# Hybrid attention and linear-attention block on 8 cores: drains of own and halo keys and values, chunk sums, last weight splits and bias rows in another order

## The chip, the cores and the metric

The kernel runs on the 8 cores of one Trainium2 chip as one program, each core with its own inputs and no exchange between cores. The time is the device time of the slowest core in microseconds, as the median of several runs. The profile is one execution.

## The reference, cut to what matters

Each row of x goes through an RMS norm and one combined projection. One half of its columns feeds causal attention with 8 heads of 64, 2 key/value heads, a window of 128 rows, a bias by distance and a sink per head. The other half feeds a gated linear attention with 4 heads (keys 64, values 128), whose state runs over all rows before. Both are gated, concatenated, projected and added to x, and a last norm follows.

```python
def hybrid_layer(x, norm_gain, w_in, w_gate_up, b_gate, rel_bias, sinks, gla_norm_gain, w_out):
    h = rmsnorm(x, norm_gain)
    q_a, k_a, v_a, z_a, q_g, k_g, v_g, z_g, r_g = jnp.split(h @ w_in, idx, axis=-1)
    attn = sliding_window_attention(q_a, k_a, v_a, sinks, rel_bias) * jax.nn.silu(z_a)
    gk = jax.nn.log_sigmoid(r_g @ w_gate_up + b_gate) / 16.0
    o = gla_chunked(q_g, k_g, v_g, gk)      # chunks of 64; state <- exp(b_last) * state + k_to_end^T v
    gla = rmsnorm(o, gla_norm_gain) * jax.nn.silu(z_g)
    return x + jnp.concatenate([attn, gla], axis=-1) @ w_out

def reference(x, ...):                      # x is (1, 2048, 1024), one layer
    return rmsnorm(hybrid_layer(x, ...), final_norm_gain)
```

## The kernel before

Each core owns 256 rows (tiles 0 and 1) and computes their output alone. For the state of the linear attention it needs all earlier rows, so it runs over up to 14 earlier tiles in reverse order, in pairs (TURNS: 1, 2, 3, 4, 5, 6, 0, 7; pair 0 is the own one). In each turn TensorE computes keys and gate ranks of a pair (keys_gates), the gates (r_transposes, gates), transposes of the summed decays (decay_transposes) and adds the weighted keys times x to four PSUM banks m_bank (state_product). This is the prefix; prefix_done waits for its last product. Tile 2 is also the halo: the 128 rows just before the own ones, whose keys and values the window needs.

All matmuls are done with numbers split in two: a rounded part (hi) and the rest (lo). ScalarE makes hi (split_hi, L455, and others), VectorE makes lo (split_lo, L465, and others). Three of four products of the parts are added up (SPLIT).

Weights come in groups: G_KVQG (own keys, values and linear-attention queries), G_V, G_Q (attention queries), G_ZA and G_ZG (gates), G_OUT0 and G_OUT1. Each group has four pieces of 512 KB with two kt slices each, loaded by load_w (issue at L509) into w_raw, which holds two pieces. So load_w waits for w_lo, the count of slices whose lo is done, of the piece two before. All loads are issued by SyncE, in the order of its program, on one queue. The bias rows are loaded by load_bias (L553): 1 MB, gathered in 1 KB runs from a small table line_dram, and load_bias(P, ...) fetches half of them again later. They lie where prefix buffers were, hence prefix_done ahead of them. GpSimd adds a penalty to them (L691), and VectorE's bias_max (L1315) needs that.

PSUM banks for projections are acc[0] and acc[1], in the order ACC_ORDER: kvqg0, kvqg1, v0, q0, q1, v1, za0, ... A use waits until the one two before it is drained. So queries(1), which fills q1, waits for the eviction of v0 (scaled_out, L1005) on ScalarE, and v0 for that of kvqg0. Own keys and values are drained by kv_out(1) and kv_out(2) on VectorE, the halo's by kv_out(0) (L1131, L1132, L1135), out of g_bank.

Every engine runs its own program in order, and the order is written out by hand; semaphores tie them. Around the change they are, with the names and lines that the steps touch:

- ScalarE, turn q: key_decays(q-1), log_gate(0) in the last turn, weight splits, xt and x splits, ranks_hi(q), log_gate(q); own_keys_scale (L775) at the end of the last turn but one. Behind the turns: splits of G_V, key_decays(7), own_decays_exp (L807, L809, L811), split_hi of all of G_Q, prefix_done, four copies mt_s (L1011), split_hi of ZA 0 and 1, two k2t (L1015, L1018), the eviction of v0 (L1005), ZA 2 and 3, queries_hi(0) (L928), ZA 4 and 5, queries_hi(1), ZA 6 and 7.
- VectorE, turn q: weighted_keys(q-1) (L1173, L1180, L1184), log_sigmoid(0), ranks_lo, own_scan in the last turn, x_part_hi (L1114), x_part_lo (L1118), log_sigmoid(q) (L1144), decay_scan(q) (L1155). Behind the turns: four splits of G_V, weighted_keys(7), own_decays (L1191 to L1197), then G_Q's splits with the three kv_out between them, the lo parts of mt_s, k2t and ZA.
- TensorE: state_product(6, ..) with r_transposes(7) and gates(7) between, kvqg1 with decay_transposes(7), halo_keys_values, state_product(7, ..), v0, the key transposes (L1642), queries(0) and queries(1) (L1720), v1 with scores(0, 0) (L1737) in it, scores(0, 4). decay_transposes is L1574, state_product L1589, project L1610.
- SyncE: the loads, G_Q, ZA 0 and 2, then the bias rows, ZA 4 and 6, G_ZG 0, 2, 4, bias rows again, and so on.

Of the kernel before, what the change touches and what calls it, by code (L numbers as in the profile page):

```python
# [30 lines left out]
KT = D // P  # L31
OWN = S // NCORES
PAIR = 2 * P
PAIRS = S // PAIR
# [26 lines left out]
HALF = KT // 2  # L61

G_KR, G_KVQG, G_V, G_Q, G_ZA, G_ZG, G_OUT0, G_OUT1 = range(8)
# [81 lines left out]
def hybrid_block(nc, xt_first, xt, x, consts, up, w_kr, w_groups, final_norm_gain, out):  # L145
# [3 lines left out]
    with ExitStack() as ctx:  # L149
# [278 lines left out]
        def wait_w_loaded(eng, g, kt):  # L428
            n = w_piece(g, kt)
            if g == G_KR and kt >= HALF:  # L430
                eng.wait_ge(wkr_loaded[n - 2], 16)
            else:
                eng.wait_ge(w_loaded[n % 2], 16 * (n // 2 + (1 if n < 2 else 0)))
# [15 lines left out]
        def split_hi(act, g, kts):  # L449

            if 0 in kts:
                w_free(act, g)
            for kt in kts:
                wait_w_loaded(act, g, kt)
                nc.scalar.activation(w_home(g)[:, 0, kt, :], w_raw_at(g, kt), ACT.Copy,  # L455
                                     scale=w_gain(g, kt)).then_inc(w_hi, 1)
# [15 lines left out]
        PIECES = [[], [], [], W_EARLY[0:2], W_EARLY[2:3], W_EARLY[3:4], W_EARLY[4:6], W_EARLY[6:8]]  # L472
# [4 lines left out]
        with nc.Block() as block:  # L477
            @block.sync
            def _(sp):
# [22 lines left out]
                def load_w(g, kt):  # L502
                    n = w_piece(g, kt)
                    if g == G_KR:
                        dst = w_raw[:, n, :, 0:KR] if n < 2 else x_raw[:, n - 2, 0:2 * KR].rearrange("p (k c) -> p k c", k=2)
                        sp.dma_start(dst, w_kr[n]).then_inc(w_loaded[n] if n < 2 else wkr_loaded[n - 2], 16)
                        return
                    sp.wait_ge(w_lo, 2 * n - 2 if n >= 6 else split_count(G_KR, 2 * (n - 4) + 1))
                    sp.dma_start(w_raw[:, n % 2], w_groups[g - 1, kt // 2]).then_inc(w_loaded[n % 2], 16)  # L509
# [34 lines left out]
                        sp.dma_start(line_dram.ap(), line[:]).then_inc(line_stored, 16)  # L544
                for kt in range(0, KT, 2):
                    load_w(G_Q, kt)
                load_w(G_ZA, 0)
                load_w(G_ZA, 2)
                sp.wait_ge(line_stored, 16)
                prefix_done(sp)  # L550

# [3 lines left out]
                      .then_inc(loaded, 16)  # L555

                load_bias(0, bias_loaded)
                load_w(G_ZA, 4)
                load_w(G_ZA, 6)
                load_w(G_ZG, 0)  # L560
                load_w(G_ZG, 2)
                load_w(G_ZG, 4)
# [170 lines left out]
            def _(act):  # L733
# [35 lines left out]
                def own_keys_scale():  # L769

                    act.wait_ge(rstd_ready, squared(1))
                    act.wait_ge(kr_moved, 2)
                    act.wait_ge(r_ready, ranked(1))
                    for t in range(2):
                        nc.scalar.activation(kg_own[:, t, 0:GKW], kg_own[:, t, 0:GKW], ACT.Copy,  # L775
                                             scale=rstd[:, t:t + 1]).then_inc(own_scaled, 1)
# [8 lines left out]
                def log_gate(q):  # L785

                    n = turn(q)
                    act.wait_ge(gate_filled, n + 1)
                    if n >= 1:
                        act.wait_ge(ls_ready, n)  # L790
                    nc.scalar.activation(l_abs[:], g_bank[:, :], ACT.Abs).then_inc(l_ready, 1)  # L791
                    act.wait_ge(l_ready, 3 * n + 1)
                    nc.scalar.activation(l_abs[:], l_abs[:], ACT.Exp, scale=-1.0).then_inc(l_ready, 1)
                    act.wait_ge(l_ready, 3 * n + 2)
                    nc.scalar.activation(l_abs[:], l_abs[:], ACT.Ln, bias=1.0).then_inc(l_ready, 1)
# [8 lines left out]
                def own_decays_exp():  # L804

                    act.wait_ge(fsum_ready, 2)
                    nc.scalar.activation(fexp[:], fsum[:], ACT.Exp, scale=1.0 / GATE_NORM).then_inc(fexp_ready, 1)  # L807
                    act.wait_ge(b_mid, 1)
                    nc.scalar.activation(e_up[:].rearrange("p j t i -> p j (t i)"), b_own[:, :, 0:PAIR], ACT.Exp,  # L809
                                         scale=1.0 / GATE_NORM)  # L810
                    nc.scalar.activation(e_dn[:].rearrange("p j t i -> p j (t i)"), b_own[:, :, 0:PAIR], ACT.Exp,  # L811
                                         scale=-1.0 / GATE_NORM).then_inc(decay_ready, 1)
# [35 lines left out]
                for q in range(2, PAIRS):  # L848
                    key_decays(q - 1)
                    if q == PAIRS - 1:  # L850
                        log_gate(0)
                    for g, kt in PIECES[q][0:1] if q == PAIRS - 1 else PIECES[q]:
                        split_hi(act, g, range(kt, kt + 2))
                    if 2 < q < PAIRS - 1:
                        square_x(2 * q + 2)
                    if 2 * q + 4 < STEPS:
                        xt_part_hi(2 * q + 4)
                    ranks_hi(q)
                    if q + 1 < PAIRS:
                        keys_out(2 * q + 2)  # L860
                    log_gate(q)
                    if q == 2:
                        square_x(6)
                    elif q + 1 < PAIRS:
                        square_x(2 * q + 3)
                    if 2 * q + 5 < STEPS:
                        xt_part_hi(2 * q + 5)
                    x_part_hi(2 * q + 1)
                    if q + 1 < PAIRS:
                        keys_out(2 * q + 3)  # L870
                    if q == 2:
                        square_x(7)
                    if q in OWN_SQUARES:
                        square_x(OWN_SQUARES.index(q))
                    if q == PAIRS - 2:
                        ranks_hi(0)
                        own_keys_scale()
                for g, kt in PIECES[PAIRS - 1][1:2]:
                    split_hi(act, g, range(kt, kt + 2))
                key_decays(PAIRS - 1)  # L880
                own_decays_exp()


                def tp_hi(use, dst, done):
# [120 lines left out]
                    nc.scalar.activation(dst, acc[b][:, :], ACT.Copy, scale=scale[:, t:t + 1])\  # L1005
                        .then_inc(acc_drained[b], 1)

                split_hi(act, G_Q, range(KT))
                prefix_done(act)
                for b in range(4):  # L1010
                    nc.scalar.activation(mt_s[:, 0, 2 * b:2 * b + 2, :],  # L1011
# [62 lines left out]
            def _(dve):  # L1074
# [41 lines left out]
                def x_part_lo(i):  # L1116
                    dve.wait_ge(x_hi[i % 2], i // 2)
                    nc.vector.tensor_tensor(x_s[:, i % 2, 1, :], x_raw[:, i % 4, :], x_s[:, i % 2, 0, :].bitcast(F32),  # L1118
                                            ALU.subtract).then_inc(x_lo, 1)
# [18 lines left out]
                def log_sigmoid(q):  # L1138

                    n = turn(q)  # L1140
                    dve.wait_ge(l_ready, 3 * n + 3)
                    if n >= 1:
                        dve.wait_ge(scanned, n)
                    nc.vector.scalar_tensor_tensor(out=ls[:, :, 0:PAIR],  # L1144
                                                   in0=g_bank[:, :].rearrange("p (j u) -> p j u", j=2), scalar=0.0,
                                                   in1=l_abs[:].rearrange("p (j u) -> p j u", j=2), op0=ALU.min,
                                                   op1=ALU.subtract).then_inc(ls_ready, 1)
# [90 lines left out]
                for q in range(2, PAIRS):  # L1238
                    weighted_keys(q - 1)
                    if q == PAIRS - 1:  # L1240
                        log_sigmoid(0)
                        ranks_lo(q)
                        own_scan()
                    else:
                        for g, kt in PIECES[q]:
                            split_lo(dve, g, range(kt, kt + 2))
                        ranks_lo(q)
                    if 2 * q + 4 < STEPS:
                        xt_part_lo(2 * q + 4)
                    x_part_hi(2 * q)  # L1250
                    x_part_lo(2 * q)
                    log_sigmoid(q)
                    decay_scan(q)
                    if 2 * q + 5 < STEPS:
                        xt_part_lo(2 * q + 5)
                    x_part_lo(2 * q + 1)
                    if q < PAIRS - 1:
                        decay_carry(q)
                    if q == PAIRS - 2:
                        ranks_lo(0)  # L1260
                for g, kt in PIECES[PAIRS - 1]:
                    split_lo(dve, g, range(kt, kt + 2))
                weighted_keys(PAIRS - 1)
                own_decays()


                def split_hi_dve(g, kts):
# [177 lines left out]
                                            mt_s[:, 0, 2 * b:2 * b + 2, :].bitcast(F32), ALU.subtract).then_inc(mt_lo, 1)  # L1445

                split_lo(dve, G_Q, range(2))
                kv_out(1)
                split_lo(dve, G_Q, range(2, HALF))
                kv_out(2)  # L1450
                split_lo(dve, G_Q, range(HALF, KT))
                kv_out(0)
                prefix_done(dve)
                for b in range(4):
                    mt_part_lo(b)
# [514 lines left out]
```

## Time and profile before

| | us |
|---|---|
| median of 3 runs | 232.36 (232.33 to 232.66) |
| the profiled execution's own time | 230.79 |
| its longest span, core 7 | 228.2 |
| spans of the cores 0 to 7 | 224.6, 228.0, 227.9, 224.8, 228.1, 225.1, 225.6, 228.2 |
| busy on core 7: TensorE, VectorE, ScalarE, GpSimd | 212.0, 164.6, 145.5, 65.5 |
| mean granted clock of TensorE, cores 0 to 7 | 0.985 to 0.998 |

The span runs from the first to the last instruction of a core; the time has some 2.6 us around it. Rows of a timeline give start, duration, engine, line, operation, what it writes and reads, and how many instructions stand in the row; the bracket says how long the engine sat idle before it and what released it. TensorE is busy for 93% of the span. An engine whose row has no bracket had no gap worth telling. Rows of a window of SyncE give when a transfer was issued; when it landed is seen by the wait of the engine that used it.

### The profile page before, as it was taken

Reading aid. Unit: us, or ns where it says so; the run is one execution under the profiler, and the core shown is the slowest. Engines: PE = TensorE matmul, PEld = TensorE weight load, DVE = VectorE, ACT = ScalarE, POOL = GpSimd, SP = SyncE. Lnnn points to the kernel's source line nnn. Section 1 sums busy time; section 2 is a strip of 40 time slices with the busy share of each in tenths; the row PEclk is TensorE's granted clock in tenths of the full one; section 3 lists DMA queues with packets and bytes.
Section 4 is the critical chain, followed back from the end, with each engine's and each line's share of the span. In section 5 each row is a group of like instructions: output and inputs, shape, how many; then the busy total and the mean of one; then the engine's idle time right before and its main releaser. Section 6 shows DMA issues by size and latency. Waiting matters only on the chain.

```text
span 228.1 us, 4899 instructions; the slowest of 8 cores (224.6 to 228.2 us)
## 1 busy us (share of the span) xinstructions
PE 212.0 (93%) x1452; PEld 192.3 (84%) x1452; DVE 164.6 (72%) x291; ACT 145.5 (64%) x297; POOL 65.5 (29%) x103
## 2 busy tenths in 40 slices
PE   3699998999999999999899879999999999999990
PEld 3589998999999999979799679989867867888890
DVE  5665884899969799764987493499896757846532
ACT  2668573797958698736715583449659994873421
POOL 4002715075765359540000000500020235250110
PEclk9999999999999999999999979999999999999997
DMA  4999999549799443500053569453632503564022
GB/s 79 281 324 329 346 328 316 172 142 269 231 240 307 124 149 105 187 0 3 0 171 96 164 149 174 171 182 107 179 103 83 180 6 91 165 224 170 0 92 92
DMA packets 13161, 37.24 MB, mean 163 GB/s; under 512 B 1352, under 2 KB 4304, under 8 KB 13136
## 3 DMA queue, kind: packets, MB, share of 16 engines
q1 hardware_dynamic: 12992, 36.74, 52.4%
q8 instruction: 12, 0.20, 0.4%
q10 hardware_dynamic: 144, 0.20, 0.2%
q14 instruction: 13, 0.11, 0.2%
HBM read 35.87 MB, written 1.06 MB: 162 GB/s over the span
## 4 chain that ended last, share of the span: by engine, by line
PE 79%; DVE 6%; DMA 5%; issue 4%; ACT 3%; SPq 1%; POOLq 0%; POOL 0%; DVEq 0%; ACTq 0%
PE acc L1610 21%; PE acc L1540 15%; PE m_bank L1589 14%; PE m_bank L1540 5%; PE acc L1720 5%; DMA w_raw<-w_kr 3%; PE m_bank L1654 2%; DMA w_raw<-w_groups 2%; PE m_bank L1637 2%; DVE w_slot L465 2%; PE m_bank L1737 2%; PE sfx L1756 2%; PE sfx L1574 2%; PE sfx L1785 1%; PE acc L1785 1%
## 5 line engine op out<-in xcount | busy, mean ns | idle before, releaser
L1610 PE MATMUL acc<-w_slot,xt_own 128*128 128x512 f32 x192 | 47.7, 398 | 0.0
L1589 PE MATMUL m_bank<-kw_s,x_s 128*128 128x256 f32 x336 | 44.0, 285 | 1.3 <-DVE kw_s L1184 1.3
L1589 PEld LDWEIGHTS m_bank<-kw_s,x_s 128*128 128x128 f32 x336 | 41.5, 191 | 1.8 <-issue 1.6
L1610 PEld LDWEIGHTS acc<-w_slot,xt_own 128*128 128x128 f32 x192 | 35.0, 188 | 8.0 <-issue 0.8
L465 DVE SCALAR_TENSOR_TENSOR w_slot<-w_raw,const,w_slot 128x512 fp32r<-128x512 f32 x48 | 34.8, 770 | 9.5 <-ACT w_slot L455 9.4
L455 ACT ACTIVATE w_slot<-w_raw,const 128x512 fp32r<-128x512 f32 x46 | 30.3, 716 | 14.0 <-DMA w_raw<-w_groups 14.0
L1540 PE MATMUL acc<-wkr,xt_s 128*128 128x272 f32 x240 | 32.3, 290 | 0.0
L1540 PEld LDWEIGHTS acc<-wkr,xt_s 128*128 128x128 f32 x240 | 30.6, 188 | 0.2
L1098 DVE TENSOR_TENSOR xt_s<-xt_raw,xt_s 128x1024 fp32r<-128x1024 f32 x13 | 15.8, 1218 | 3.4 <-ACT xt_s L741 3.1
L1118 DVE TENSOR_TENSOR x_s<-x_raw,x_s 128x1024 fp32r<-128x1024 f32 x14 | 17.2, 1226 | 0.8
L610 POOL TENSOR_SCALAR ms<-ss 128x1 f32<-128x1 f32 x16 | 4.6, 290 | 43.5 <-ACT junk L759 43.1
L1610 PE MATMUL acc<-w_slot,mix_t 128*128 128x512 f32 x72 | 17.1, 396 | 0.0
L628 POOL TENSOR_SCALAR r_s<-kx,rstd 128x48 f32<-128x48 f32 x14 | 16.3, 1164 | 2.1 <-ACT kx L767 2.1
L613 POOL TENSOR_TENSOR rstd<-ms,neg_half 128x1 f32<-128x1 f32 x16 | 15.6, 973 | 2.7 <-POOL ms L610 0.5
L1610 PEld LDWEIGHTS acc<-w_slot,mix_t 128*128 128x128 f32 x72 | 13.5, 188 | 3.1
L691 POOL TENSOR_SCALAR bias<-bias,const 128x1024 f32<-128x1024 f32 x1 | 2.9, 2862 | 44.9 <-DMA bias<-bias_lines 44.9
L759 ACT ACTIVATE junk<-x_raw 128x1024 bf16<-128x1024 f32 x14 | 14.7, 1049 | 0.9 <-DMA x_raw<-x 0.7
L741 ACT ACTIVATE xt_s<-xt_raw 128x1024 fp32r<-128x1024 f32 x12 | 12.6, 1052 | 1.3 <-DMA xt_raw<-xt 1.3
L1720 PE MATMUL acc<-xt_own,w_slot 128*128 128x256 f32 x96 | 12.7, 296 | 0.0
L1720 PEld LDWEIGHTS acc<-xt_own,w_slot 128*128 128x128 f32 x96 | 12.5, 206 | 0.0
L791 ACT ACTIVATE l_abs<-g_bank 128x512 f32<-128x512 f32 x8 | 4.8, 599 | 9.4 <-PE g_bank L1562 9.4
L669 POOL TENSOR_TENSOR gate_s<-z_s,rden 128x512 f32<-128x512 f32 x2 | 2.2, 1106 | 26.2 <-ACT z_s L940 26.2
(197 smaller groups left out, 366.4 us busy)
## 6 DMA issues: line engine op xcount, KB each, us to landing
w_raw<-w_groups SPq DMA_DIRECT2D x28, 512.0 KB, 4.1
xt_raw<-xt SPq DMA_DIRECT2D x14, 512.0 KB, 8.9
x_raw<-x SPq DMA_DIRECT2D x14, 512.0 KB, 5.4
xt_raw<-xt_first SPq DMA_DIRECT2D x4, 256.0 KB, 6.2
x_own<-x SPq DMA_DIRECT2D x2, 512.0 KB, 7.9
bias<-bias_lines SPq DMA_DIRECT2D x1, 1024.0 KB, 12.0
y_flat<-x SPq DMA_DIRECT2D x1, 1024.0 KB, 8.9
out<-probs_t SPq DMA_DIRECT2D x2, 320.0 KB, 2.3
```

Of the source, the lines that this page charges most:

```text
L455: nc.scalar.activation(w_home(g)[:, 0, kt, :], w_raw_at(g, kt), ACT.Copy, scale=w_gain(g, kt)).then_inc(w_hi, 1)
L465: nc.vector.scalar_tensor_tensor(out=w_home(g)[:, 1, kt, :], in0=w_raw_at(g, kt), scalar=w_gain(g, kt), in1=w_home(g)[:, 0, kt, :].bitcast ...
L613: nc.gpsimd.tensor_tensor(rstd[:, cols], ms[:, cols], neg_half[:, 0:1], ALU.pow)\
L628: nc.gpsimd.tensor_scalar(r_s[:, turn(q) % 2, s, :].rearrange("p (b c) -> p b c", c=32)[:, 0:3, 0:GR], kr_home(i)[:, GKW:KR].unsqueeze(1). ...
L741: nc.scalar.activation(xt_split(i)[:, 0], xt_raw[:, i % XTB], ACT.Copy).then_inc(xt_hi, 1)
L759: nc.scalar.activation(junk[:], src, ACT.Square, accum_out=ss[:, i:i + 1]).then_inc(ss_ready, 1)
L1098: nc.vector.tensor_tensor(xt_split(i)[:, 1], xt_raw[:, i % XTB], xt_split(i)[:, 0].bitcast(F32), ALU.subtract).then_inc(xt_lo, 1)
L1118: nc.vector.tensor_tensor(x_s[:, i % 2, 1, :], x_raw[:, i % 4, :], x_s[:, i % 2, 0, :].bitcast(F32), ALU.subtract).then_inc(x_lo, 1)
L1540: last = nc.tensor.matmul(dst, src[:, a, kt, :], wkr[:, w, kt, :], start=(kt == 0 and n == 0), stop=(kt == KT - 1 and n == 2))
L1589: last = nc.tensor.matmul(m_bank[kt // 2][:, kt % 2 * GKW:kt % 2 * GKW + GKW], x_s[:, s, a, kt * P:(kt + 1) * P], kw_s[:, w, s, :], start= ...
L1610: last = nc.tensor.matmul(acc[b][:, :], src, w_home(g)[:, w, kt, :], start=(kt == 0 and n == 0), stop=(kt == KT - 1 and n == 2))
L1720: last = nc.tensor.matmul(acc[acc_no(use) % 2][:, c * 2 * P:(c + 1) * 2 * P], w_home(G_Q)[:, w, kt, first:first + P], xt_own[:, :, a, kt, ...
```

## The change

On SyncE the bias rows are issued right behind the last piece of G_Q, so that ZA pieces 0 and 2 come behind them instead of ahead. On ScalarE own_keys_scale moves from the end of the last turn but one into the last turn, behind key_decays(6), and own_decays_exp moves from ahead of G_Q's splits into their middle. On VectorE kv_out(1) moves into the last turn, ahead of log_sigmoid(0); x_part_lo(14) goes behind decay_scan(7); of G_V's last four splits two are put behind weighted_keys(7); kv_out(2) and kv_out(0) follow them, ahead of G_Q's splits; own_decays goes behind the first two of these. No instruction is added or taken away.

```diff
@@ -544,8 +544,6 @@
                         sp.dma_start(line_dram.ap(), line[:]).then_inc(line_stored, 16)
                 for kt in range(0, KT, 2):
                     load_w(G_Q, kt)
-                load_w(G_ZA, 0)
-                load_w(G_ZA, 2)
                 sp.wait_ge(line_stored, 16)
                 prefix_done(sp)
 
@@ -555,8 +553,8 @@
                       .then_inc(loaded, 16)
 
                 load_bias(0, bias_loaded)
-                load_w(G_ZA, 4)
-                load_w(G_ZA, 6)
+                for kt in range(0, KT, 2):
+                    load_w(G_ZA, kt)
                 load_w(G_ZG, 0)
                 load_w(G_ZG, 2)
                 load_w(G_ZG, 4)
@@ -848,6 +846,7 @@
                 for q in range(2, PAIRS):
                     key_decays(q - 1)
                     if q == PAIRS - 1:
+                        own_keys_scale()
                         log_gate(0)
                     for g, kt in PIECES[q][0:1] if q == PAIRS - 1 else PIECES[q]:
                         split_hi(act, g, range(kt, kt + 2))
@@ -874,11 +873,9 @@
                         square_x(OWN_SQUARES.index(q))
                     if q == PAIRS - 2:
                         ranks_hi(0)
-                        own_keys_scale()
                 for g, kt in PIECES[PAIRS - 1][1:2]:
                     split_hi(act, g, range(kt, kt + 2))
                 key_decays(PAIRS - 1)
-                own_decays_exp()
 
 
                 def tp_hi(use, dst, done):
@@ -1005,7 +1002,9 @@
                     nc.scalar.activation(dst, acc[b][:, :], ACT.Copy, scale=scale[:, t:t + 1])\
                         .then_inc(acc_drained[b], 1)
 
-                split_hi(act, G_Q, range(KT))
+                split_hi(act, G_Q, range(HALF))
+                own_decays_exp()
+                split_hi(act, G_Q, range(HALF, KT))
                 prefix_done(act)
                 for b in range(4):
                     nc.scalar.activation(mt_s[:, 0, 2 * b:2 * b + 2, :],
@@ -1238,6 +1237,7 @@
                 for q in range(2, PAIRS):
                     weighted_keys(q - 1)
                     if q == PAIRS - 1:
+                        kv_out(1)
                         log_sigmoid(0)
                         ranks_lo(q)
                         own_scan()
@@ -1248,9 +1248,12 @@
                     if 2 * q + 4 < STEPS:
                         xt_part_lo(2 * q + 4)
                     x_part_hi(2 * q)
-                    x_part_lo(2 * q)
+                    if q < PAIRS - 1:
+                        x_part_lo(2 * q)
                     log_sigmoid(q)
                     decay_scan(q)
+                    if q == PAIRS - 1:
+                        x_part_lo(2 * q)
                     if 2 * q + 5 < STEPS:
                         xt_part_lo(2 * q + 5)
                     x_part_lo(2 * q + 1)
@@ -1258,10 +1261,13 @@
                         decay_carry(q)
                     if q == PAIRS - 2:
                         ranks_lo(0)
-                for g, kt in PIECES[PAIRS - 1]:
+                for g, kt in PIECES[PAIRS - 1][0:1]:
                     split_lo(dve, g, range(kt, kt + 2))
                 weighted_keys(PAIRS - 1)
-                own_decays()
+                for g, kt in PIECES[PAIRS - 1][1:2]:
+                    split_lo(dve, g, range(kt, kt + 2))
+                kv_out(2)
+                kv_out(0)
 
 
                 def split_hi_dve(g, kts):
@@ -1445,11 +1451,8 @@
                                             mt_s[:, 0, 2 * b:2 * b + 2, :].bitcast(F32), ALU.subtract).then_inc(mt_lo, 1)
 
                 split_lo(dve, G_Q, range(2))
-                kv_out(1)
-                split_lo(dve, G_Q, range(2, HALF))
-                kv_out(2)
-                split_lo(dve, G_Q, range(HALF, KT))
-                kv_out(0)
+                own_decays()
+                split_lo(dve, G_Q, range(2, KT))
                 prefix_done(dve)
                 for b in range(4):
                     mt_part_lo(b)
```

## Rows read from the trace of the kernel before

**Rows 1.** which core ends last; us of span, mean granted clock

```profile
core 7: 228.2 us, clock 0.992
```

**Rows 2.** TensorE's timeline of core 7: start, duration, line, operation, gap before

```profile
103.85 3.11 PE L1589 MATMUL m_bank<-kw_s,x_s 128*128 128x256 f32 x24 [0.56 <-DVE kw_s L1184]
...
106.80 0.40 PE L1553 MATMUL g_bank<-ident,r_s 128*128 128x128 f32 x2
...
113.87 0.63 PE L1574 MATMUL sfx<-ident,since 128*128 128x128 f32 x4 [0.71 <-DVE since L1155]
...
132.66 0.63 PE L1642 MATMUL sfx<-ident,k_s 128*128 128x128 f32 x4 [1.21 <-DVE va L1135]
...
133.26 11.76 PE L1720 MATMUL acc<-xt_own,w_slot 128*128 128x256 f32 x96
...
152.37 1.37 PE L1737 MATMUL m_bank<-k2t,q2t 128*128 128x256 f32 x8 [0.82 <-DVE probs L1315]
```

**Rows 3.** TensorE's timeline of core 1, the same place

```profile
132.65 0.63 PE L1642 MATMUL sfx<-ident,k_s 128*128 128x128 f32 x4 [2.40 <-DVE va L1135]
...
133.26 13.26 PE L1720 MATMUL acc<-xt_own,w_slot 128*128 128x256 f32 x96
```

**Rows 4.** window of core 1: busy per engine, then PEclk, DMA share, GB/s

```profile
133.00:137.00 4.00, 4.00 (x23) 4.00 (x22) 3.94 (x7) 2.51 (x6) 0.00 (x0) 0.57 0.75 180
```

**Rows 5.** ScalarE's timeline of core 7

```profile
127.02 1.34 ACT L455 ACTIVATE w_slot<-w_raw,const 128x512 fp32r<-128x512 f32 x2 [3.31 <-DMA w_raw<-w_groups]
129.41 1.34 ACT L455 ACTIVATE w_slot<-w_raw,const 128x512 fp32r<-128x512 f32 x2 [1.05 <-DMA w_raw<-w_groups]
...
132.76 1.34 ACT L455 ACTIVATE w_slot<-w_raw,const 128x512 fp32r<-128x512 f32 x2
...
134.75 0.69 ACT L1005 ACTIVATE vb<-acc,rstd 128x512 f32<-128x512 f32 x1
...
145.93 1.34 ACT L455 ACTIVATE w_slot<-w_raw,const 128x512 fp32r<-128x512 f32 x2 [5.36 <-DMA w_raw<-w_groups]
```

**Rows 6.** SyncE's DMA issues of core 7, timelines of short windows

```profile
125.82 0.33 SPq L509 DMA_DIRECT2D w_raw<-w_groups  x1
129.33 0.33 SPq L509 DMA_DIRECT2D w_raw<-w_groups  x1
131.72 0.33 SPq L509 DMA_DIRECT2D w_raw<-w_groups  x1
132.20 0.39 SPq L553 DMA_DIRECT2D bias<-bias_lines  x1
...
136.08 0.34 SPq L509 DMA_DIRECT2D w_raw<-w_groups  x1
```

**Rows 7.** SyncE's issue of the bias rows on core 0

```profile
130.34 0.39 SPq L553 DMA_DIRECT2D bias<-bias_lines  x1
```

**Rows 8.** ScalarE on core 0, the first weight piece behind the bias rows

```profile
141.77 1.34 ACT L455 ACTIVATE w_slot<-w_raw,const 128x512 fp32r<-128x512 f32 x2 [3.07 <-DMA w_raw<-w_groups]
```

**Rows 9.** VectorE's timeline of core 7

```profile
105.94 0.69 DVE L1144 SCALAR_TENSOR_TENSOR ls<-g_bank,l_abs 128x512 f32<-128x512 f32 x1 [2.01 <-ACT l_abs L795]
...
110.20 1.23 DVE L1118 TENSOR_TENSOR x_s<-x_raw,x_s 128x1024 fp32r<-128x1024 f32 x1
111.45 0.69 DVE L1144 SCALAR_TENSOR_TENSOR ls<-g_bank,l_abs 128x512 f32<-128x512 f32 x1
...
114.65 2.74 DVE L465 SCALAR_TENSOR_TENSOR w_slot<-w_raw,const,w_slot 128x512 fp32r<-128x512 f32 x4
...
119.58 0.42 DVE L1197 TENSOR_TENSOR b_own<-b_own,bl 128x256 f32<-128x256 f32 x1
...
123.30 0.48 DVE L1131 TENSOR_SCALAR qg<-acc,rq 128x256 f32<-128x256 f32 x1
...
131.96 0.34 DVE L1135 TENSOR_SCALAR va<-g_bank,rstd 128x128 f32<-128x128 f32 x1
```

**Rows 10.** the page's line of GB/s in 40 slices of the span

```profile
GB/s 79 281 324 329 346 328 316 172 142 269 231 240 307 124 149 105 187 0 3 0 171 96 164 149 174 171 182 107 179 103 83 180 6 91 165 224 170 0 92 92
```

## The prediction, made before the changed kernel was built or run

> **What bounds the kernel now.** I read the list of cores first: core 7 ends last, with a span of 228.2 us [rows 1]. The chain of waits and the timeline of TensorE agree on it: from 110 us on TensorE runs almost without a gap, so only what opens or closes a gap on TensorE moves the end. Four gaps of core 7 lie near the change [rows 2]: 0.56 us before the state product at 103.85 (for weighted keys), 0.71 before the decay transposes at 113.87 (for the scan), 1.21 before the key transposes at 132.66 (for the halo values, L1135), and 0.82 before the second scores at 152.37 (for the bias addition, L1315). On core 1 the third gap is 2.40 us, and the 96 query matmuls behind it take 13.26 us, against 11.76 on core 7 [rows 2, 3]; over 133 to 137 us the mean granted clock of core 1 was 0.57 [rows 4], a stretch at 1.2 GHz instead of 2.4. So a gap of 2.4 us was followed by a loss of 1.5 us in clock, one of 1.2 us by none.
>
> Then I read ScalarE and SyncE's DMA issues over 115 to 150 us, since the change also moves a 1 MB transfer. What the reader is to see: ScalarE waits 5.36 us, until 145.93, for a weight piece issued at 136.08, behind the bias rows issued at 132.20 [rows 5, 6]. A piece issued with nothing of that size ahead, at 125.82, was used at 129.41, 3.6 us later [rows 5, 6]. So a weight piece behind the bias rows lands 13.7 us after their issue (145.93 - 132.20), and on core 0, the lighter case, 11.4 us (141.77 - 130.34) [rows 7, 8].
>
> **Keys, own scale, own values.** own_keys_scale goes behind key_decays(6) on ScalarE, so the weighted keys come up to 0.7 us sooner, and the gap of 0.56 can close. But r_transposes(7) wait for log_sigmoid(0), which does not move: it ends at 105.94 + 0.69 = 106.63, and they start at 106.80 [rows 2, 9]. What is won ahead of them is waited off in front of them. Bounds 0 and -0.56; I take 0. kv_out(1) in front of log_sigmoid(0) costs VectorE three operations of at most 0.48 us, under 1.3 in all, in a stretch of 2.01 us in which it waits for the logarithm [rows 9]. It costs nothing; without that cover it would be 1.3 us.
>
> x_part_lo(14) ends at 110.20 + 1.23 = 111.43 and log_sigmoid(7) starts right behind it at 111.45 [rows 9], while the logarithm was there near 111.3 (0.2 for the hop). Moved behind the scan it lets the decay transposes come **0.16 us** sooner, out of a gap of 0.71. Next in line is the logarithm itself, hence no more.
>
> **VectorE up to the bias rows.** That x_part_lo puts the first V piece, which started at 114.65, about 0.95 later (1.12 less 0.16) [rows 9]. The four operations took 2.74 us, and weighted keys with own_decays ran from 117.39 to 120.00, 2.6 us, of which 1.9 were keys [rows 9]. Now: V4, V5 to 117.0, keys to 118.9 (TensorE wants them at 119.8), V6, V7 to 120.2, and with that the issue of Q piece 2 moves from 117.5 to 120.2. kv_out(2) and kv_out(0) end near 122.2: the halo values are there 10 us before 131.96 + 0.34 [rows 9]. The **1.21 us gap is gone**. Q0, Q1 and own_decays end near 124.4; the exponentials of the decays (1.5 us) fall between landings and are needed at 158. Q piece 2 lands at 120.2 + 3.6 = 123.8. As the piece that landed at 127.02 let the next be issued at 129.33, 2.3 later [rows 5, 6], Q piece 6 is issued at 126.1, before at 125.82 [rows 6]. TensorE needs it near 136. No cost in any of this.
>
> **The bias rows.** The prefix is done near 125.6, so they are issued 0.5 behind Q piece 6, as 132.20 stands behind 131.72 [rows 6]: at **126.6**, 5.6 us sooner. But on SyncE's queue the G_ZA pieces 0 and 2, which had been in front, are now behind them. ZA piece 0 is issued near 129.3 as before, when its buffer is free [rows 6], and travels behind 1 MB. It lands at 126.6 + 11.4 = **138.0** (core 0's pace) to 126.6 + 13.7 = **140.3** (core 7's), and no longer by 132.76 [rows 5]. Queued behind that wait on ScalarE, in order: split_hi of ZA 0 and 1, both k2t, the eviction of v0 (scaled_out), ZA 2 and 3, queries_hi(0). And queries(1) on TensorE write v0's bank and wait for that eviction. From the split's start to the eviction's end it is 134.75 + 0.69 - 132.76 = 2.7 us [rows 5]; with 0.3 for the hop, queries(1) start at **141.0 to 143.3**. They could start at 139.14 - 1.21 - 0.16 = 137.8 (139.14 is 133.26 plus half of 11.76 [rows 2]). That is a stall of **3.2 to 5.5 us** in place of one of 1.2.
>
> Behind it, the gap of 0.82 at 152.37 goes [rows 2], since the bias rows are there and VectorE reaches bias_max sooner relative to TensorE; the later pieces of G_ZA and G_ZG are late by less than TensorE is. And the clock: 3.2 to 5.5 us is above the 2.40 of core 1, so I take its loss, **1.5 us**. The bounds are 0, and 3.0 (twice core 1's), as no longer stall of this kind is in the trace.
>
> **Sum for core 7,** by the start of queries(1) against 139.14: +1.9 (light) or +4.2 (heavy); less 0.8 for the gap at 152.37; plus 1.5 for the clock: **+2.6 to +4.9**. The gains of 0.16 and 1.21 are in it. The slowest of eight cores sets the time, so I take a value above the low end, +3.6. The profiled execution took 230.79 us, 2.6 more than its slowest span; it would be 234.4. The median of the runs, 232.36, is 1.57 above it, and I keep that distance: **236.0 us**, +1.5%.
>
> The Trainium skill, "DMA: Bandwidth & Descriptors", section "Anatomy of one DMA — SWDGE (gpsimd) path", fits a DMA by about 2.0 us plus bytes over 436 GB/s. An estimate from it for the bias rows and the piece behind them (1.5 MB) is 5.6 us; by it there is no stall and the first rival's time stands. The trace speaks against it here, with 11.4 and 13.7 us for the same 1.5 MB; the fit is for another issuing path.
>
> **Rivals.** (1) *The bias rows are out of the way in time, and the change is faster.* Place: the landing of ZA piece 0. There is no stall if it lands by 137.8 - 3.0 = 134.8, that is within 8.2 us of the bias issue. For it: at the 346 GB/s of a full slice [rows 10] 1 MB needs 3.0 us and a piece 1.5, so behind Q piece 6 (landed 129.7) ZA piece 0 would be there at 134.2; and there would be no wait either if the queue didn't keep its order. Against it: both paces seen for these rows. Time: 228.2 - 0.16 - 1.21 - 0.82 = 226.0 on core 7, core 1 lower still (2.40 and 1.5 less), so 232.36 - 2.2 = 230.2 us. Chance 0.16. (2) *The gains pay for the stall.* A landing between 134.8 and 137, a stall of 1 to 2 us and no loss of clock: 231.9 to 232.8 us. Chance 0.06. (3) *The stall costs more:* the clock stays low twice as long, or the delayed ZA pieces open a second gap ahead of za0: 1.5 to 3 us more, 237.5 to 239. Chance 0.05. (4) *The halo wait isn't removed,* because kv_out(0) still ends behind something late. With the stall it adds nothing, as queries(1) are held by the eviction anyway; so it has no time and no chance of its own.
>
> **How the numbers follow.** The forecast with the stall has 0.73 at 236.0; its own range is 233.5 (the low end without a loss of clock) to 238.6 (the high end with about twice the loss). The range for 8 in 10 takes in the second rival too: 232.0 to 238.6. A measurement of this kernel can tell about 0.2%, 0.46 us, from no change. Slower is the forecast and rival 3, 0.78; same is rival 2, 0.06; faster is rival 1, 0.16.
>
> **What would show it.** Right: bias rows issued near 126.6; on ScalarE a wait of 5 to 7 us for w_raw ahead of L455, ending at 138 to 140; on TensorE a gap of 3 us or more in the middle of the L1720 group, released by the eviction of v0 (L1005), and a granted clock near 0.5 behind it; no gap ahead of L1642, none at L1737. Wrong: ZA piece 0 there by 135 and L1720 as one block of 11.76 us, which is rival 1. If the gap is there and the clock stays at 1.0, the third term falls, and the time is near 234.5.

## The result and the profile after

The changed kernel takes 236.74 us (median, 235.12 to 237.23), the kernel before 232.35 beside it: ratio 1.0183, 95% interval 1.0123 to 1.0242. It is slower by 4.4 us. The forecast was 236.0.

The page of the changed kernel, its busy line and its chain, first. It is that of core 5, the slowest in this execution; the page of before is that of core 7. TensorE's busy time is 213.2 us against 212.0, in a span 6.5 us longer. In the chain, the share of TensorE fell from 79% to 68% of the span, and that of DMA rose from 5% to 14%:

```profile
span 234.7 us, 4899 instructions; the slowest of 8 cores (226.9 to 234.7 us)
...
PE 213.2 (91%) x1452; PEld 193.3 (82%) x1452; DVE 164.7 (70%) x291; ACT 145.8 (62%) x297; POOL 66.6 (28%) x103
...
PE 68%; DMA 14%; DVE 5%; issue 4%; ACT 4%; POOL 2%; SPq 1%; POOLq 0%; ACTq 0%; DVEq 0%
```

TensorE's timeline of core 7, the core of [rows 2] (start, duration, line, operation, gap before and its releaser; L1556 is the r transposes, L1577 the decay transposes, L1645 the key transposes, L1723 the queries, L1740 the scores):

```profile
107.10 0.41 PE L1556 MATMUL g_bank<-ident,r_s 128*128 128x128 f32 x2 [0.43 <-DVE ls L1143]
...
114.03 0.63 PE L1577 MATMUL sfx<-ident,since 128*128 128x128 f32 x4 [0.55 <-DVE since L1154]
...
131.46 0.60 PE L1645 MATMUL sfx<-ident,k_s 128*128 128x128 f32 x4
...
132.03 5.99 PE L1723 MATMUL acc<-xt_own,w_slot 128*128 128x256 f32 x48
144.12 7.89 PE L1723 MATMUL acc<-xt_own,w_slot 128*128 128x256 f32 x48 [6.10 <-ACT vb L1002]
...
158.37 1.11 PE L1740 MATMUL m_bank<-k2t,q2t 128*128 128x256 f32 x8
```

The halo gap (1.21 and, on core 1, 2.40 us in [rows 2, 3]) and the gap of 0.82 at the second scores are gone. In their place stands one gap of 6.10 us in the middle of the queries, ended by the eviction of v0. The 48 matmuls behind it take 7.89 us instead of 5.99. That is the clock, here in windows of core 7. The third number from the end is the mean granted clock; at 0.50 TensorE runs at 1.2 GHz instead of 2.4:

```profile
144.00:146.00 2.00, 1.89 (x9) 1.92 (x10) 1.78 (x4) 1.97 (x4) 0.00 (x0) 0.50 0.75 231
146.00:148.00 2.00, 2.00 (x11) 2.00 (x11) 1.68 (x3) 1.39 (x3) 0.00 (x0) 0.50 0.56 121
148.00:150.00 2.00, 2.00 (x17) 2.00 (x17) 1.12 (x2) 0.12 (x1) 0.00 (x0) 0.88 0.43 172
```

SyncE's issues of core 7, in order Q piece 6, bias rows, ZA piece 0 (compare [rows 6]; ZA piece 0 was issued at 129.33 before, so it is not issued later now, it only lands later):

```profile
126.55 0.33 SPq L509 DMA_DIRECT2D w_raw<-w_groups  x1
127.03 0.39 SPq L551 DMA_DIRECT2D bias<-bias_lines  x1
129.37 0.33 SPq L509 DMA_DIRECT2D w_raw<-w_groups  x1
```

ScalarE on core 7 (compare [rows 5]): it splits Q piece 6, copies mt_s (not shown), waits 6.55 us for ZA piece 0 and then goes through both k2t to the eviction:

```profile
131.36 1.34 ACT L455 ACTIVATE w_slot<-w_raw,const 128x512 fp32r<-128x512 f32 x2 [2.97 <-DMA w_raw<-w_groups]
...
141.20 1.33 ACT L455 ACTIVATE w_slot<-w_raw,const 128x512 fp32r<-128x512 f32 x2 [6.55 <-DMA w_raw<-w_groups]
142.44 0.57 ACT L1014 ACTIVATE k2t<-sfx 128x512 fp32r<-128x512 f32 x1
142.92 0.37 ACT L1017 ACTIVATE k2t<-g_bank 128x256 fp32r<-128x256 f32 x1
143.18 0.69 ACT L1002 ACTIVATE vb<-acc,rstd 128x512 f32<-128x512 f32 x1
```

ZA piece 0 lands 14.2 us after the issue of the bias rows (141.20 - 127.03). The bias rows themselves took what they took before: GpSimd's addition to them starts at 138.25 on this core, 11.2 us after their issue (143.47 and 11.3 before).

Q piece 6, issued 0.48 us ahead of the bias rows, is late as well on half of the cores: 4.8 to 5.6 us from issue to use on cores 0, 3, 5 and 7, 3.6 to 3.9 on the others. The same four cores have the longer gaps in the queries, 5.1 to 6.6 us against 2.8 to 4.0. Why these four isn't known.

### The profile page after: what moved, and what is told of

The parts are those of the page before. It is cut to its first block, busy times and chain, and to the rows that moved or that the text cites. A ratio compares the mean times of both kernels' runs of the same rounds, so it can differ in the third digit from the quotient of the medians.

```text
span 234.7 us, 4899 instructions; the slowest of 8 cores (226.9 to 234.7 us)
## 1 busy us (share of the span) xinstructions
PE 213.2 (91%) x1452; PEld 193.3 (82%) x1452; DVE 164.7 (70%) x291; ACT 145.8 (62%) x297; POOL 66.6 (28%) x103
## 4 chain that ended last, share of the span: by engine, by line
PE 68%; DMA 14%; DVE 5%; issue 4%; ACT 4%; POOL 2%; SPq 1%; POOLq 0%; ACTq 0%; DVEq 0%
PE acc L1613 21%; PE m_bank L1592 13%; PE acc L1543 12%; DMA w_raw<-w_groups 6%; DMA up_raw<-up 5%; PE acc L1723 4%; PE m_bank L1657 2%; DMA xt_raw<-xt_first 2%; DVE w_slot L465 2%; PE m_bank L1640 2%; PE m_bank L1740 2%; PE sfx L1759 2%; PE sfx L1577 1%; PE sfx L1788 1%; PE acc L1788 1%
## 5 line engine op out<-in xcount | busy, mean ns | idle before, releaser
L465 DVE SCALAR_TENSOR_TENSOR w_slot<-w_raw,const,w_slot 128x512 fp32r<-128x512 f32 x48 | 34.9, 771 | 13.9 <-ACT w_slot L455 13.8
L1723 PE MATMUL acc<-xt_own,w_slot 128*128 128x256 f32 x96 | 14.2, 317 | 6.3 <-ACT vb L1002 6.3
L1723 PEld LDWEIGHTS acc<-xt_own,w_slot 128*128 128x128 f32 x96 | 13.9, 226 | 6.4 <-issue 6.4
## 6 DMA issues: line engine op xcount, KB each, us to landing
bias<-bias_lines SPq DMA_DIRECT2D x1, 1024.0 KB, 11.6
```

The lines of the kernel that those rows point to most:

```text
L465: nc.vector.scalar_tensor_tensor(out=w_home(g)[:, 1, kt, :], in0=w_raw_at(g, kt), scalar=w_gain(g, kt), in1=w_home(g)[:, 0, kt, :].bitcast ...
L1723: last = nc.tensor.matmul(acc[acc_no(use) % 2][:, c * 2 * P:(c + 1) * 2 * P], w_home(G_Q)[:, w, kt, first:first + P], xt_own[:, :, a, kt, ...
```

## The experiments

All ratios are to the kernel before on the same chip; e1 to e4 ran on one chip, e5 to e8 on another, and its median was 231.3 us on both. Two theories stood at the start. Mine: the bias rows, moved ahead of ZA piece 0, delay that piece, ScalarE's order carries the delay to the eviction of v0, and TensorE waits. The rival: the moved drains and splits themselves are late for something. A third came up on the way: the place in the queue is not what matters, the size of the transfer is.

**e1: the change without the early bias rows.**

```diff
                 for kt in range(0, KT, 2):
                     load_w(G_Q, kt)
+                load_w(G_ZA, 0)
+                load_w(G_ZA, 2)
                 sp.wait_ge(line_stored, 16)
                 prefix_done(sp)
...
                 load_bias(0, bias_loaded)
-                for kt in range(0, KT, 2):
-                    load_w(G_ZA, kt)
+                load_w(G_ZA, 4)
+                load_w(G_ZA, 6)
```

> The changed kernel with SyncE's order alone put back: ZA pieces 0 and 2 ahead of the bias rows. Theory (the bias rows hold ZA piece 0, ScalarE waits for it, and with it the eviction of v0 that queries(1) need): no gap inside the query matmuls, no loss of clock, no gap ahead of the key transposes; but the bias rows are late again, so a gap of 1 to 2 us ahead of the second scores takes over most of what the halo wait gave on the cores with slow transfers. About 231.6 us, 230.2 to 232.4. Rival (the moved drains and splits themselves delay TensorE): 235 us or more, with the gap still there.

Measured: 1.0030 (0.9999 to 1.0062), the time of before. The queries are one block, without a halo gap ahead, and the gap is at the second scores. TensorE of core 7, where that gap is largest:

```profile
131.25 11.75 PE L1725 MATMUL acc<-xt_own,w_slot 128*128 128x256 f32 x96
...
153.12 1.37 PE L1742 MATMUL m_bank<-k2t,q2t 128*128 128x256 f32 x8 [3.59 <-DVE probs L1323]
```

So the slowdown of the change comes from the early issue of the bias rows, and the rival falls. But the drains alone bring nothing: TensorE reaches the second scores sooner and waits there up to 3.59 us for bias_max, more than the 1 to 2 us I expected. On this core ScalarE waits 6.95 us, until 146.68, for the ZA piece behind the bias rows, and queries_hi(1) and then bias_max stand behind that wait:

```profile
146.68 1.34 ACT L455 ACTIVATE w_slot<-w_raw,const 128x512 fp32r<-128x512 f32 x2 [6.95 <-DMA w_raw<-w_groups]
```

**e2: the early bias rows alone, in the kernel before.**

```diff
-                load_w(G_ZA, 0)
-                load_w(G_ZA, 2)
                 sp.wait_ge(line_stored, 16)
...
                 load_bias(0, bias_loaded)
-                load_w(G_ZA, 4)
-                load_w(G_ZA, 6)
+                for kt in range(0, KT, 2):
+                    load_w(G_ZA, kt)
```

> The kernel before with SyncE's order alone changed: bias rows ahead of ZA pieces 0 and 2. Theory: the rows are issued near 126.3, ZA piece 0 lands 11 to 14.5 us later, the eviction of v0 ends 2.7 us behind that, so a gap of 2 to 5 us opens inside the query matmuls, with a loss of clock of 0 to 2 us; about 235.5 us, 234 to 238. Rival (the moved drains and splits are to blame): 232.4 us as before.

Measured: 1.0107 (1.0077 to 1.0136), 233.72 us: slower as expected, but by less, and just below the range given. Core 1, TensorE and then ScalarE's wait for ZA piece 0:

```profile
134.84 0.63 PE L1640 MATMUL sfx<-ident,k_s 128*128 128x128 f32 x4 [3.06 <-DVE va L1133]
...
135.44 7.49 PE L1718 MATMUL acc<-xt_own,w_slot 128*128 128x256 f32 x48
143.33 5.99 PE L1718 MATMUL acc<-xt_own,w_slot 128*128 128x256 f32 x48 [0.41 <-ACT vb L1003]
```

```profile
140.41 1.34 ACT L455 ACTIVATE w_slot<-w_raw,const 128x512 fp32r<-128x512 f32 x2 [5.54 <-DMA w_raw<-w_groups]
```

ZA piece 0 is late here too (11.6 to 13.8 us behind the bias issue), but the halo wait, still there with 1.1 to 3.6 us, lies ahead of the same eviction and hides a part of it: on this core all but 0.41, on core 3 it leaves 2.88. I had priced the new gap without the old one in front of it. The two parts of the change don't add up: taking the halo wait away uncovers the eviction.

**e3: the eviction ahead of ZA's splits.** The bias rows stay early.

```diff
-                split_hi(act, G_ZA, range(2))
                 act.wait_ge(kt_filled, 1)
...
                 scaled_out(vb[:, 0, :], "v0", 0, rstd)
-                split_hi(act, G_ZA, range(2, HALF))
                 queries_hi(0)
+                split_hi(act, G_ZA, range(HALF))
...
-                split_lo(dve, G_ZA, range(2))
                 dve.wait_ge(kt_hi, 1)
...
-                split_lo(dve, G_ZA, range(2, HALF))
                 queries_lo(0)
+                split_lo(dve, G_ZA, range(HALF))
```

> The changed kernel with the eviction of v0, both k2t and queries_hi(0) ahead of the splits of ZA on ScalarE, and k2t lo and queries_lo(0) ahead of them on VectorE; SyncE's order as in the changed kernel. Theory (it is the order on ScalarE that carries the wait to TensorE): the query matmuls are one block again, at full clock, though ZA piece 0 lands as late as in the changed kernel; ZA 4 is late too, queries_hi(1) stand behind it, so a gap of 0 to 3 us ahead of the second scores; about 232 us, 230.5 to 233.5. Rival (the 1 MB transfer slows TensorE's work or the memory for all, whatever ScalarE's order): 235 to 237 us as the changed kernel.

Measured: 1.0079 (1.0052 to 1.0106), against 1.0198 for the change (e8). Core 5, TensorE and then ScalarE's wait for ZA pieces 0 and 2:

```profile
131.71 11.75 PE L1721 MATMUL acc<-xt_own,w_slot 128*128 128x256 f32 x96
...
152.83 1.37 PE L1738 MATMUL m_bank<-k2t,q2t 128*128 128x256 f32 x8 [2.85 <-DVE probs L1320]
```

```profile
140.41 2.56 ACT L455 ACTIVATE w_slot<-w_raw,const 128x512 fp32r<-128x512 f32 x4 [1.41 <-DMA w_raw<-w_groups]
```

The gap in the queries is gone, though ScalarE still gets the piece only at 140.41, 13.2 us behind the bias issue. So the order of the programs is the carrier, as the theory said. The edit moved VectorE's order along with ScalarE's; that it is ScalarE's which held TensorE is read from the releaser of the gap in the change, the eviction. A gap comes back at the second scores, 1.7 to 2.9 us, behind the next late piece (on core 5 ScalarE waits 3.42 us for it, until 146.39). The range in microseconds that I gave held, but the time is 0.8% above before and not equal to it.

**e4: the bias rows in two halves,** the first ahead of ZA piece 0, the second behind ZA piece 2; all else as in the change. load_bias_heads(h), whose definition is left out here, loads the rows of the four heads from h on, 512 KB in 1 KB runs.

```diff
-                load_bias(0, bias_loaded)
-                for kt in range(0, KT, 2):
-                    load_w(G_ZA, kt)
+                load_bias_heads(0)
+                load_w(G_ZA, 0)
+                load_w(G_ZA, 2)
+                load_bias_heads(AH // 2)
+                load_w(G_ZA, 4)
+                load_w(G_ZA, 6)
...
-                pool.wait_ge(bias_loaded, 16)
+                pool.wait_ge(bias_loaded, 32)
```

> The changed kernel with the bias rows loaded in two halves of 512 KB, heads 0 to 3 ahead of ZA piece 0, heads 4 to 7 behind ZA piece 2. Theory (ZA piece 0 waits for the bytes ahead of it in the queue): it lands some 3.5 us sooner than in the changed kernel, 7.5 to 11 us behind the first half's issue; the gap inside the query matmuls is 0 to 2.5 us and costs no clock; about 231.5 us, 230.3 to 233.5. Rival (the wait is a fixed latency of a transfer of short runs, not its bytes): the landing and the time stay as in the changed kernel, 236 to 237 us.

Measured: 228.16 us, 0.9863 (0.9838 to 0.9889): 1.4% faster than before, the best version. Core 4, its slowest: the issue of the first half, ScalarE's wait, the queries:

```profile
126.82 0.39 SPq L556 DMA_DIRECT2D bias<-bias_lines  x1
```

```profile
135.06 1.34 ACT L455 ACTIVATE w_slot<-w_raw,const 128x512 fp32r<-128x512 f32 x2 [1.29 <-DMA w_raw<-w_groups]
...
137.04 0.69 ACT L1010 ACTIVATE vb<-acc,rstd 128x512 f32<-128x512 f32 x1
```

```profile
132.02 11.94 PE L1731 MATMUL acc<-xt_own,w_slot 128*128 128x256 f32 x96
```

ZA piece 0 lands 8.2 us behind the issue (6.7 and 7.5 on two other cores) instead of 11.1 to 14.6. The eviction ends at 137.73, just as the queries need it. There is no gap at the halo or at the second scores, and at most 0.2 us in the queries. It came out better than I had expected: 228.16 us lies below the range of 230.3 to 233.5, and the gap is at the low end of the 0 to 2.5 us that I allowed for. The fixed latency, the rival here, falls. But the edit halves two things at once, the bytes ahead of the piece and the number of their 1 KB runs, and which of the two counts was not tried.

**e5: the halves alone,** without the moved drains and splits. Its edit is that of e4 on the kernel before.

> The kernel before with the bias rows in two halves (heads 0 to 3 ahead of ZA piece 0, heads 4 to 7 behind ZA piece 2) and none of the moved drains and splits. Theory (the moved drains are worth the halo wait of 1 to 3.5 us and the clock behind it, which bias rows can't give): a gap of 1 to 3 us ahead of the key transposes stays, none at the second scores; 0.3 to 1.0% faster than before, so slower than the same halves with the moved drains (1.4% faster). Rival (only the bias transfer mattered, the drains are worth nothing): 1.2 to 1.5% faster than before.

Measured: 1.0023 (1.0001 to 1.0044). Both sides were off: the halves alone bring nothing. TensorE of core 5:

```profile
134.24 0.73 PE L1648 MATMUL sfx<-ident,k_s 128*128 128x128 f32 x4 [2.50 <-DVE va L1141]
...
135.05 13.08 PE L1726 MATMUL acc<-xt_own,w_slot 128*128 128x256 f32 x96
```

The halo wait of 1.2 to 2.5 us is what remains, with 1.3 us of clock behind it on this core. Against e4 the moved drains and splits are worth 1.6%, 3.7 us. So the two parts need each other: drains alone 1.003, halves alone 1.002, both 0.986.

**e6: late bias rows, with the queries and bias_max ahead of ZA 4 to 7.** It is e1 with, on ScalarE and VectorE:

```diff
-                split_hi(act, G_ZA, range(HALF, HALF + 2))
                 queries_hi(1)
-                split_hi(act, G_ZA, range(HALF + 2, KT))
+                split_hi(act, G_ZA, range(HALF, KT))
...
-                split_lo(dve, G_ZA, range(HALF, HALF + 2))
                 queries_lo(1)
-                split_lo(dve, G_ZA, range(HALF + 2, KT))
                 bias_max(0, 0)
+                split_lo(dve, G_ZA, range(HALF, KT))
```

> The changed kernel with the bias rows late (ZA 0 and 2 ahead of them), and queries_hi(1), queries_lo(1) and bias_max(0, 0) ahead of the splits of ZA 4 to 7. Theory (with late bias rows it is the ZA piece behind them that holds queries_hi(1) and bias_max, not the bias rows themselves, which GpSimd has ready by 147 to 148.5): the gap of 2 to 3.6 us ahead of the second scores falls under 1 us; 0.5 to 1.3% faster than before. Rival (the bias rows' own landing sets bias_max): the gap stays at 2 us or more and the time is that of before, within 0.4%.

Measured: 1.0143 (1.0115 to 1.0171): 1.4% slower, where 0.5 to 1.3% faster was expected. The gap at the second scores is gone, as the theory said. On seven cores bias_max now waits for nothing but the scores, so it was the ZA piece that had held it; on core 0 it waits 2.64 us for GpSimd's addition, so the bias rows are next in line. But ZA's splits, now behind bias_max on VectorE, free the buffer late: SyncE issues the first ZG piece at 153.04 on core 0 (147.43 in e1), ScalarE waits for it until 157.09, and the exponentials and k_dec come late. Core 0, SyncE, ScalarE, TensorE:

```profile
153.04 0.33 SPq L509 DMA_DIRECT2D w_raw<-w_groups  x1
```

```profile
157.09 1.33 ACT L455 ACTIVATE w_slot<-w_raw,const 128x512 fp32r<-128x512 f32 x2 [7.70 <-DMA w_raw<-w_groups]
```

```profile
159.66 0.63 PE L1640 MATMUL g_bank<-ident,probs 128*128 128x128 f32 x4 [2.52 <-ACT probs L957]
163.29 1.09 PE L1640 MATMUL m_bank<-ident,probs 128*128 128x128 f32 x4 [3.00 <-DVE k_dec L1293]
```

A wait moved by order alone came back larger: 5.5 us on core 0 and 3.6 to 4.7 on the others, in place of 0 to 3.6.

**e7: the bias rows on the other queue.** The changed kernel, with ScalarE issuing them.

```diff
-                split_hi(act, G_Q, range(HALF, KT))
+                split_hi(act, G_Q, range(HALF, HALF + 2))
+                act.wait_ge(line_stored, 16)
+                prefix_done(act)
+                act.dma_start(bias[:, :, 0:2 * P], ...).then_inc(bias_loaded, 16)
+                split_hi(act, G_Q, range(HALF + 2, KT))
...
-                sp.wait_ge(line_stored, 16)
-                prefix_done(sp)
-                load_bias(0, bias_loaded)
```

> The changed kernel with the first bias load issued by ScalarE on its own queue, behind the split of G_Q's slices 4 and 5 and ahead of ZA piece 0's issue by about a microsecond. Theory of order (a piece waits because it stands behind 1 MB in one queue): ZA piece 0 shares the engines with the bias rows instead of waiting for them, lands 5 to 8 us after its issue instead of 9 to 12, the gap inside the query matmuls is 0 to 2.5 us; 0.5% slower to 0.8% faster than before. Rival (it is the bytes on the 16 engines, whatever the queue): it lands as in the changed kernel, the gap is 3 to 6 us, 1.5 to 2% slower than before.

Measured: 1.0219 (1.0193 to 1.0244), as the change (1.0198 in e8). On core 2 the rows are issued by ScalarE at 127.67, ZA piece 0 by SyncE at 129.77, and ScalarE gets it at 141.04, 11.3 us after its issue (11.8 on core 7 of the change):

```profile
127.67 0.40 ACTq L1007 DMA_DIRECT2D bias<-bias_lines  x1
```

```profile
129.77 0.33 SPq L509 DMA_DIRECT2D w_raw<-w_groups  x1
```

```profile
141.04 1.33 ACT L455 ACTIVATE w_slot<-w_raw,const 128x512 fp32r<-128x512 f32 x2 [6.16 <-DMA w_raw<-w_groups]
```

```profile
143.96 8.46 PE L1725 MATMUL acc<-xt_own,w_slot 128*128 128x256 f32 x48 [6.34 <-ACT vb L999]
```

Over all cores it is 9.2 to 11.6 us on two queues and 8.6 to 12.1 on one. My theory of the queue's order falls here; its rival holds. A second queue doesn't let the piece past the 1 MB. That Q piece 6, issued ahead of the bias rows, is late as well in the changed kernel fits with this and not with a strict order. The Trainium skill, "DMA: Bandwidth & Descriptors", section "Issuing engines are not separate DMA queues", says that transfers issued by different engines run on the same 16 DMA engines and interleave there. The trace agrees: 11.3 us on two queues, 11.8 on one. How the engines share their time between the two transfers isn't seen from this.

**e8: the changed kernel again,** beside e5 to e7.

> The changed kernel again, beside the others on one chip: a gap of 3 to 6 us inside the query matmuls, 1 to 2.4% slower than before.

Measured: 1.0198 (1.0171 to 1.0225). The gaps in the queries are 2.8 us (core 4) to 5.92 (core 3), a little under the 3 us expected as the least.

## Where the prediction was right and where it was off, point by point

- **Early keys: taken as 0, and so it was.** The gap of 0.56 went, and one of 0.43 stands in front of the r transposes, as the step said it would. Of the difference of 0.13 hardly anything is left in the starts: core 7 of the changed kernel ran 0.33 us later than before ahead of these keys, and still 0.30 later at the r transposes. kv_out(1) fits into the idle stretch: VectorE still waits 1.45 us for the logarithm behind it (2.01 in [rows 9]).
- **x_part_lo: -0.16 us**, measured 0.71 to 0.55.
- **Halo gap gone:** yes. The halo values are drained at 122.25 (121.91 + 0.34 on L1134 of core 7); the prediction had 122.2.
- **Issues:** Q piece 6 at 126.55 and bias rows at 127.03, predicted 126.1 and 126.6 for this core, which was still 0.16 later at the decay transposes than before.
- **ZA piece 0: the term that was mis-sized.** Predicted 11.4 to 13.7 us behind the bias issue. Measured 11.1 to 14.6: 11.1 on cores 2 and 6, 14.2 on core 7, 14.4 on core 5, 14.6 on core 3. The bounds came from two cores of the kernel before. All eight cores of it span 11.4 to 13.8, so a range read from one execution was too narrow at both ends for the changed kernel. The reason given, that the queue keeps its order, is not what the runs show: e7 has the same lateness on two queues, and Q piece 6, ahead of the bias rows, was late too. What e4 shows is that half the transfer costs the piece less.
- **Wait to queries(1):** 2.7 + 0.3 us behind the landing; measured 144.12 - 141.20 = 2.92.
- **Gap: 3.2 to 5.5 predicted, 2.84 (core 6) to 6.62 (core 3) measured**, 6.10 on core 7. The forecast's releaser, the eviction of v0, is the one in the trace.
- **Clock: 1.5 taken, bounds 0 and 3.** Measured 1.9 on core 7 (7.89 - 5.99), 0 on core 6, and the most, 2.7, on core 2 (8.68 - 6.00), behind a gap of only 2.91. The bounds held; the idea behind 1.5, that a longer gap costs as much as core 1's, doesn't sort the cores.
- **Second scores:** the gap of 0.82 is gone.
- **Sum:** +2.6 to +4.9 for core 7. Measured, in the same terms: +5.0 for the start of queries(1), -0.8 for the second scores, +1.9 for the clock, +6.1 in all; its span rose by 5.3 us, from 228.2 to 233.5. Both are above the high end, by the late piece and the clock; the 0.8 us between them came back at and behind the second scores.
- **The time:** 236.74 us against 236.0, a rise of 4.4 against 3.6, in the range. The mechanism is the one in the trace, but the nearness of the number is in part luck. The profiled execution was forecast at 234.4 and took 237.23. Before the change the profiled execution lay 1.57 us below the median, and the forecast kept that distance; after it, it lies 0.49 above the median, which made up for most of the miss.
- **Rivals.** The landing that the first rival needed, within 8.2 us of the bias issue, is what e4 reached by sending half the transfer, without a stall. The second rival's time was added up wrong: a stall of 1 to 2 us on top of 230.2 us is 231.2 to 232.2, not 231.9 to 232.8. The measured time is far from either.

## What to carry to other kernels

A large transfer that is issued earlier makes late the small ones issued around it; ask who reads those, and what else stands behind that reader in its program. Here a 512 KB piece, whose products TensorE computed only 25 us after it landed (core 7 of the change, 166.24), blocked an eviction that TensorE needed at once. Cutting the transfer in two and interleaving it with the pieces kept both, and turned +2% into -1.4%. And parts of a change on one chain are not to be priced apart. Each of the two gains was worth nothing alone, since the other's wait stayed or grew: at the second scores from at most 0.9 us before to as much as 3.6 in e1, at the halo from 0.9 to 2.5 us before to 1.2 to 2.5 in e5.

## What the runs showed of the hardware

A gap on TensorE doesn't cost clock by its length alone. One of 2.84 us was followed by full clock (core 6 of the change, first line below), while one of 2.80 at the same place in e8 (core 4) was followed by 8.66 us for the same 48 matmuls. One of 2.49 cost nothing either (core 3 of e1), while 2.00 us on core 5 of e1 (second line) brought the mean granted clock over 152 to 160 us down to 0.79:

```profile
139.50 5.99 PE L1723 MATMUL acc<-xt_own,w_slot 128*128 128x256 f32 x48 [2.84 <-ACT vb L1002]
```

```profile
152.59 2.04 PE L1742 MATMUL m_bank<-k2t,q2t 128*128 128x256 f32 x8 [2.00 <-DVE probs L1323]
```

What else decides was not tried. And a 512 KB piece, 3.6 us from issue to landing when nothing large was ahead (core 7 before), took 8.6 to 12.1 us when 1 MB in 1 KB runs had been issued 2.2 to 2.8 us before it on the same queue (the change), and 9.2 to 11.6 with the 1 MB on the other queue (e7).
